# Hybrid decoder trunk: the order of weight units where one expert ends and the next begins

**Trace summary.** How to read it: one execution, slowest core, us unless ns; L and a number is a source line. 1 busy time by engine, 2 the same in 40 slices (tenths; PEclk the granted TensorE clock), 3 DMA queues, 4 the chain that set the end, 5 groups by cost and what they waited for, 6 DMA issues and landing times.

```text
span 1346.8 us, 18649 instructions
## 1 busy us (share of the span) xinstructions
PE 1296.4 (96%) x6348; PEld 1071.2 (80%) x6348; DVE 994.2 (74%) x950; ACT 810.9 (60%) x801; POOL 45.8 (3%) x90
## 2 busy tenths in 40 slices
PE   8999899999899998999999999999999999999996
PEld 7988778888688877887887887887887887887885
DVE  5645754444454476988988988988988988988886
ACT  4354443333445444777777777777777777777774
POOL 3101100000100100000000000000000000000000
PEclk9997999999899989999999999999999999999998
DMA  9722255557453232998998999999998999997990
GB/s 323 253 84 94 79 173 187 187 187 250 141 170 112 95 139 80 341 367 308 356 366 310 352 366 309 353 366 311 351 366 307 356 366 309 352 366 256 346 367 38
DMA packets 265867, 351.37 MB, mean 261 GB/s; under 512 B 11748, under 2 KB 230884, under 8 KB 265828
## 3 DMA queue, kind: packets, MB, share of 16 engines
q1 hardware_dynamic: 264820, 347.19, 75.7%
q0 software_dynamic: 1008, 3.67, 0.8%
HBM read 349.77 MB, written 1.05 MB: 260 GB/s over the span
## 4 chain that ended last, share of the span: by engine, by line
PE 94%; DVE 3%; ACT 2%; issue 1%; DMA 0%; POOL 0%; DVEq 0%; POOLq 0%; ACTq 0%
PE psum L1313 28%; PE psum L1314 27%; PE psum L1315 27%; PE psum L1552 2%; PE psum L1340 2%; PE psum L1443 1%; PE psum L1343 1%; PE psum L1296 1%; PE psum L1628 1%; PE psum L1627 1%; PE psum L1637 1%; PE psum L1658 1%; PE psum L1657 0%; DMA gain<-in_mix_norm 0%; DVE rows L859 0%
## 5 line engine op out<-in xcount | busy, mean ns | idle before, releaser
L848 DVE TENSOR_TENSOR w_low<-raw,w_high 128x2048 fp32r<-128x2048 f32 x329 | 752.9, 2293 | 171.3 <-ACT w_high L543 170.9
L543 ACT ACTIVATE w_high<-raw 128x2048 fp32r<-128x2048 f32 x329 | 628.7, 1914 | 116.5 <-PE psum L1315 116.5
L1313 PE MATMUL psum<-w_high,act_high 128*128 128x512 f32 x1008 | 403.3, 400 | 4.2 <-DVE act_low L866 3.1
L1315 PE MATMUL psum<-w_high,act_low 128*128 128x512 f32 x1008 | 395.0, 392 | 0.0
L1314 PE MATMUL psum<-w_low,act_high 128*128 128x512 f32 x1008 | 393.4, 390 | 0.0
L1313 PEld LDWEIGHTS psum<-w_high,act_high 128*128 128x128 f32 x1008 | 189.8, 188 | 41.6 <-DVE act_low L866 3.8
L1315 PEld LDWEIGHTS psum<-w_high,act_low 128*128 128x128 f32 x1008 | 189.6, 188 | 41.2
L1314 PEld LDWEIGHTS psum<-w_low,act_high 128*128 128x128 f32 x1008 | 190.1, 189 | 36.8
L1313 PE MATMUL psum<-w_high,hid_high 128*128 128x512 f32 x440 | 175.3, 398 | 9.7 <-DVE hid_low L1130 9.7
L1314 PE MATMUL psum<-w_low,hid_high 128*128 128x512 f32 x440 | 175.4, 399 | 0.0
L1315 PE MATMUL psum<-w_high,hid_low 128*128 128x512 f32 x440 | 172.8, 393 | 0.0
(11 more groups left out here) (197 smaller groups left out, 924.7 us busy)
## 6 DMA issues: line engine op xcount, KB each, us to landing
raw<-in_moe_w_gate SPq DMA_DIRECT2D x176, 512.0 KB, 4.4
raw<-in_moe_w_up SPq DMA_DIRECT2D x176, 512.0 KB, 5.5
raw<-in_moe_w_down SPq DMA_DIRECT2D x88, 1024.0 KB, 5.6
raw<-in_w_in SPq DMA_DIRECT2D x24, 1024.0 KB, 8.9
raw<-in_dense_w_gate SPq DMA_DIRECT2D x22, 512.0 KB, 3.7
raw<-in_dense_w_up SPq DMA_DIRECT2D x22, 512.0 KB, 4.7
raw<-in_dense_w_down SPq DMA_DIRECT2D x11, 1024.0 KB, 4.7
raw<-in_w_out SPq DMA_DIRECT2D x8, 1024.0 KB, 5.5
```

The lines of the kernel that those rows point to most:

```text
L543: act.activation(w_high[:, split, :], raw[:, slot, :], ACT.Copy).then_inc(high_done, 1)
L848: dve.tensor_tensor(w_low[:, split, :], raw[:, slot, :], w_high[:, split, :].bitcast(F32), ALU.subtract).then_inc(low_done, 1)
L1313: pe.matmul(dst, lhs_high, rhs_high, start=first, stop=False)
L1315: return pe.matmul(dst, lhs_low, rhs_high, start=False, stop=last)
```

**Timings so far.**

| what | value |
|---|---|
| time, median of 3 | 1349.67 us (1349.09 to 1350.91) |
| span of the profiled execution | 1346.8 us |
| PE, DVE, ACT busy | 1296.4, 994.2, 810.9 us (96, 74, 60%) |
| one high copy on ACT (L543), one low subtract on DVE (L848) | 1914 ns, 2293 ns, 329 of each |
| chain that ended last | PE 94%, DVE 3%, ACT 2% |
| PE idle until `hidden` was there (L1552) | 10.0 us, 9 times |
| PE idle until `hid_low` was there (L1313) | 9.7 us, 9 times |

**Task.**

```python
D_FF = ((8 * D_MODEL // 3 + 127) // 128) * 128      # 2816
def _swiglu(u, w_gate, w_up, w_down):
    hid = jax.nn.silu(jnp.einsum('bsd,df->bsf', u, w_gate)) * jnp.einsum('bsd,df->bsf', u, w_up)
    return jnp.einsum('bsf,fd->bsd', hid, w_down)
...
    y = combine[..., 0:1] * _swiglu(u, w_gate[0], w_up[0], w_down[0]).astype(jnp.float32)
    for e in range(1, N_EXPERTS):
        y = y + combine[..., e:e + 1] * _swiglu(u, w_gate[e], w_up[e], w_down[e]).astype(jnp.float32)
```

**Modification.** At the boundary of two experts the order of the units becomes: next expert's first half, last down unit, next expert's second half. The scatter follows the second half. The split work on ScalarE and VectorE is put in the same order of units, and on VectorE the next expert's first multiply (gated times up) goes ahead of the four adds into `resid`. The dense layer keeps its order.

```diff
@@ DMA queue @@
-                down_unit(down, LAST, STEPS - 1)
+                down_unit(down, LAST, STEPS - 1, base + 1)
@@ ScalarE, ffn_steps, last step @@
-                unit_high(2, number + 3, LAST, 1)
-                silu(number, count)
-                if following:
-                    following(0)
-                x_part()
+                if blocks > 1 or not following:
...
+                else:
+
+                    following(0)
+                    silu(number, count)
+                    x_part()
+                    unit_high(3, number + 4, LAST, 1)
                 hid(count)
                 if following:
                     following(1)
@@ ScalarE, expert @@
-                        high(slot, need(slot, 1, n + 1), base + (FFN_UNITS + i), (split0 + i) % SPLITS)
+                        at = i if i else -1
+                        high(slot, need(slot, 1, n + 1), base + (FFN_UNITS + at), (split0 + at) % SPLITS)
...
-                            act.wait_ge(used, base + FFN_UNITS)
+                            act.wait_ge(used, base + (FFN_UNITS + (0 if last else 1)))
@@ VectorE, ffn_steps @@
-                mul(first_step)
+                if blocks > 1:
+                    mul(first_step)
                 unit_low(3, base + 3, RING_A[1])
                 hid(first_step)
...
+                    following(0)
+                    mul(count)
+                    x_part()
+                    unit_low(3, number + 4, LAST)
+                    hid(count)
+                    following(1)
@@ VectorE, expert @@
+                def first_mul(n):
+
+                    dve.wait_ge(activated, STEPS + n * STEPS + 1)
+                    dve.wait_ge(hid_turned, STEPS + n * STEPS)
+                    dve.tensor_tensor(hidden[:, 0:1, :], gated[:, 0:1, :], psum[:, 0:1, 256:512],
+                                      ALU.mult).then_inc(hidden_done, 1)
...
                     if not last:
                         following(2)
+                        first_mul(n + 1)
 
                     for m, (half, t, g) in enumerate(SCATTER):
@@ TensorE, ffn_steps @@
-                down(FFN_UNITS - 1, base + (FFN_UNITS - 1), first_step + (STEPS - 1), False, True)
+                if next_begun:
+
+                    next_begun()
+                    down(FFN_UNITS, base + FFN_UNITS, first_step + (STEPS - 1), False, True)
+                else:
+                    down(FFN_UNITS - 1, base + (FFN_UNITS - 1), first_step + (STEPS - 1), False, True)
@@ TensorE, expert @@
-                    if not last:
+                    def next_begun():
                         pe.wait_ge(x_high_done, n * 2 + 4)
                         pe.wait_ge(x_low_done, n * 2 + 4)
-                        gate_up_part(0, 0, base + FFN_UNITS)
-
+                        gate_up_part(0, SPLITS - 1, base + (FFN_UNITS - 1))
+
+                    ffn_steps(base, STEPS + n * STEPS, 1, split0, nothing if last else lambda: gather(n + 1),
+                              nothing if last else lambda: turn_x(n + 1), None if last else next_begun)
                     if last:
                         keep_warm(5)
+                    else:
+                        gate_up_part(1, 1, base + (FFN_UNITS + 1))
                     pe.wait_ge(give_done, n + 1)
                     for half, t, g in SCATTER:
...
-                    if not last:
-                        gate_up_part(1, 1, base + (FFN_UNITS + 1))
```

More of the change, by code:

```diff
@@ L739, in ffn_steps @@
                 number, count = base + 3 * (STEPS - 1) - 1, first_step + STEPS - 1
-                unit_high(2, number + 3, LAST, 1)
-                silu(number, count)
-                if following:
+                if blocks > 1 or not following:
+                    unit_high(2, number + 3, LAST, 1)
+                    silu(number, count)
+                    if following:
+                        following(0)
+                    x_part()
+                else:
                     following(0)
-                x_part()
+                    silu(number, count)
+                    x_part()
+                    unit_high(3, number + 4, LAST, 1)
                 hid(count)
@@ L1151, in ffn_steps @@
                 number, count = base + 3 * (STEPS - 1) - 1, first_step + STEPS - 1
[L1152 to L1156, removed]
-                    following(0)
-                    if blocks == 1:
-                        following(1)
+                if blocks > 1 or not following:
+                    unit_low(2, number + 3, LAST)
+                    mul(count)
+                    x_part()
+                    hid(count)
+                    if following:
+                        following(0)
+                else:
+                    following(0)
+                    mul(count)
+                    x_part()
+                    unit_low(3, number + 4, LAST)
+                    hid(count)
+                    following(1)
             def nothing():
@@ L1246, in following @@
                     def following(i):
-                        low((*FIRST, RING_A[0])[i], base + (FFN_UNITS + i), (split0 + i) % SPLITS)
+                        at = i if i else -1
+                        low((*FIRST, RING_A[0])[i], base + (FFN_UNITS + at), (split0 + at) % SPLITS)
                     ffn_steps(base, STEPS + n * STEPS, 1, split0, begun, x_part, None if last else following)
@@ L1272, in experts @@
                 low_x(n0)
+                first_mul(n0)
                 with dve.Fori(0, EXPERTS - 1) as e:
@@ L1555, in channel, with ffn_steps @@
                 return gate_up_blocks, gate_up_part, gate_up, down, turn
-            def ffn_steps(base, first_step, blocks, split0, in_step_before, in_last_step):
+            def ffn_steps(base, first_step, blocks, split0, in_step_before, in_last_step, next_begun=None):
                 _, _, gate_up, down, turn = channel(blocks, split0)
@@ L1641, in expert @@
                 def expert(n, base, last):
-                    ffn_steps(base, STEPS + n * STEPS, 1, split0, nothing if last else lambda: gather(n + 1),
-                              nothing if last else lambda: turn_x(n + 1))
-                    if not last:
+                    def next_begun():
                         pe.wait_ge(x_high_done, n * 2 + 4)
                         pe.wait_ge(x_low_done, n * 2 + 4)
-                        gate_up_part(0, 0, base + FFN_UNITS)
+                        gate_up_part(0, SPLITS - 1, base + (FFN_UNITS - 1))
+                    ffn_steps(base, STEPS + n * STEPS, 1, split0, nothing if last else lambda: gather(n + 1),
+                              nothing if last else lambda: turn_x(n + 1), None if last else next_begun)
                     if last:
                         keep_warm(5)
+                    else:
+                        gate_up_part(1, 1, base + (FFN_UNITS + 1))
                     pe.wait_ge(give_done, n + 1)
```

**Forecast.** The prediction took TensorE to bound the expert stage. Each of 7 boundaries would lose 0.75 us to a new wait and 0.3 us to VectorE's backlog, 7 us slower in sum: 1356.5 us, range 1345 to 1361.

**Outcome.** Run time stayed within half a per cent, up by 0.24%.

| kernel | median | runs |
|---|---|---|
| before | 1349.11 us (1348.16 to 1350.91) | 11 |
| after | 1352.07 us (1350.73 to 1355.07) | 11 |

The ratio is 1.0024, 95% interval 1.0016 to 1.0033: the change makes the kernel slower by 2.2 to 4.5 us. The profiled execution of after spans 1349.3 us, that of before 1346.8 us, with TensorE's granted clock at 0.988 and 0.986, so the clock does not explain the difference.

A forecast was written before the change was run, and what follows sets the result against it.

The forecast's parts named there:

- main mechanism: At each expert boundary, VectorE does the four adds before the next unit's low subtract, so TensorE waits 1.8 us.
- sign: Whole kernel: slower by over 0.2%, chance 0.70; within 0.2%, 0.13; faster by over 0.2%, 0.17.
- The old waits: TensorE at 7 boundaries: about 1.0 us for hid_low nearly vanishes; 1.1 us for first hidden becomes 1.0 us.
- The new wait: At each boundary, TensorE wants VectorE's late subtract at 741.3, ready near 743.1: a wait of 1.8 us.
- the two terms of the sum: 0.75 us later at each boundary plus about 0.3 us at the next turn, times 7: 7 us slower.
- The first term: TensorE at each boundary: the new wait of 1.8 us leaves it 0.75 us later than before.
- The second term: At TensorE's next turn, the VectorE backlog, with two take masks behind it, costs about 0.3 us more.
- The strongest way to the other side: VectorE reaches the adds earlier, its subtract is in time, both old waits go: near 1336 us; faster, chance 0.17.

**Why the prediction was right in its main mechanism and its sign, and more than twice too large in size.**

**The main cause.** The kernel got slower, 1352.07 us against 1349.11, because the four adds of an expert's result on VectorE (2.72 us at each of 7 boundaries), which before lay in front of a multiply that was waiting for ScalarE anyway, came to lie in a backlog that TensorE waits for. The number that shows it: leaving these adds out took the changed kernel from 1352.07 to 1338.72 us (0.9929 of the kernel before, interval 0.9911 to 0.9947), and left the kernel before where it was, 1349.98 us (1.0009, 0.9999 to 1.0018). The backlog has two halves. VectorE first stands idle for 2.26 us, since the last down unit, and with it `y`, the expert's result that ScalarE and VectorE split, comes later; then it has 15.6 us of work without a gap. With one unit's split (1.9 us on ScalarE, 2.3 us on VectorE) moved into the idle time of these two engines, the kernel took 1343.20 us; how much of this is due to either engine was not parted. With only the subtract that TensorE waits for put ahead of the adds it took 1351.78 us, as the wait just moved one unit on.

**The old waits.** The prediction said that TensorE stood about 1.0 and 1.1 us at each boundary, for the low part of the last hidden block and for the next expert's first hidden block, and that the change would nearly remove the first and leave 1.0 us of the second. The first is gone from the list of waits: the down unit began right behind the gate/up unit, 0.24 us after that one's last matmul, which is the step between two units without a wait. The second came down from 1.10 to 0.53 us, about half of the 1.0 us that was forecast to stay. Not on the list, but in the starts: the gate/up unit put in begins 0.47 to 0.50 us behind the turn of the last hidden block where a unit in the loop begins 0.13 us behind it, some 0.3 us at each boundary; here it needs the low part of the new `x`, which VectorE finished at 725.89 of the trace after, and the unit began at 726.12, which fits but was not tested. That the idle sums look alike (2.12 us a boundary before, 2.16 after) while the expert is 0.54 us longer comes in part from this gap. The other part, about 0.2 us, is in matmuls that begin a little farther apart behind a stop; why was not tested.

**The new wait.** Forecast: VectorE's late subtract makes TensorE wait 1.8 us for the unit behind the next expert's third. Measured: 1.63 us of idle time at all 7 boundaries, with the releaser and the place that were named. The forecast counts from start to start, and so counted the wait is 1.78 us (741.92 less 739.91 and the 0.23 us from one matmul to the next). It came out right although both of its ends were placed too late, by 0.35 and 0.4 us.

**The step that failed: the two terms of the sum.** The new wait "leaves the boundary 0.75 us later than before", and "the VectorE backlog ... costs about 0.3 us more at the next turn": 1.05 us at each of 7 boundaries, 7 us. Measured on the starts of TensorE's work: 0.35 us later at the unit that waited, the next expert's fourth, and 0.19 us more by the third turn, 0.54 us in all, 3.8 us at 7 boundaries; the medians are 2.96 us apart (interval 2.2 to 4.5).

The first term was a small difference of large ones, and the sum placed the whole chain about 0.4 us late. The two traces are 0.81 us apart at the turn of the new `x`; with this added, the rows of the changed kernel can be held against the times forecast:

| event | forecast | measured |
|---|---|---|
| start of the second copy of `y` on ScalarE | 732.95 | 732.78 |
| start of the silu | 737.3 | 736.89 |
| start of the turn of the next expert's first block | 738.25 | 737.90 |
| end of VectorE's late subtract | 743.1 | 742.68 |

So 0.17 us stood at the copy of `y` already. The rest came behind it: the sum had added whole durations along two in-order queues, and the rows overlap. ScalarE's second `y` copy, 731.97 + 0.60 = 732.57, is followed by the high copy at 732.47; VectorE's subtract, 734.41 + 2.29 = 736.70, by the multiply at 736.62. That is some 0.08 to 0.1 us at each link, and 0.24 us over the links from the `y` copy to the silu. The Trainium skill, page "Perfetto Trace Analysis", section "Optimizing Scalar/DVE Operations", says that the fixed access cost of a ScalarE or VectorE instruction looks about twice as long in the profiled latency as the engine is busy with it, since "the write-acknowledgement half overlaps with the next instruction"; these rows agree that there is such an overlap.

The second term, 0.3 us from VectorE's backlog and the two masks for gathering tokens (`take`) behind it, is near the 0.19 us measured, but by luck: TensorE's list has no wait at the second turn. Some 0.13 us of the 0.19 lie in the unit that waited, whose first two matmuls begin 0.34 us apart (741.92, 742.26) and not 0.23, and 0.05 us behind the second turn. Why was not tested.

**The strongest way to the other side** was that the adds would come early enough for the subtract behind them, both old waits would be gone, and the kernel would take 1336 us. The adds came 0.4 us earlier than placed, and TensorE still waited 1.63 us for that subtract. A time near 1336 us came only with the adds left out, 1338.72 us, and there 0.53 us of the old wait was still left at each boundary.

**What to carry to other kernels.**

Before filling a gap of the bound engine by reordering its work, lay out what the feeding engines do in the same stretch, each with its in-order queue: work that was free, because the next item waited for something anyway, stops being free when that item comes earlier. When a boundary moves later on one engine, look for idle time that this opens on the others, and move work that is ready into it; on two engines at once that was worth 1.2 us a boundary here, where the reorder alone had lost 0.5 us. Where an effect is the small difference of large terms, take the spacing from start to start in the rows, not the sum of durations.

**What the runs showed of the hardware.**

On ScalarE and VectorE an item's duration is slightly longer than its spacing to the next in a full queue. VectorE's subtract of 128x2048 fp32 has 2.29 us, and the item behind it begins 2.20 to 2.21 us after its start (734.41 to 736.62, 739.97 to 742.17 in the kernel with its work moved); two in a row have 4.49 us, not 4.58. On ScalarE two high copies in a row have 3.71 us, where one has 1.91. The Trainium skill, page "VectorE: DVE Perf Modes", section on the TRN2 errata, gives (N+151)/0.96 ns for an fp32 add of two tensors, 2291 ns for N = 2048; the trace agrees with 2293 ns for the duration of this subtract, and its spacing in a full queue is shorter than that.

A full queue on VectorE shows up in TensorE's list of waits as a wait for whatever stands at its end: `w_low` of a gate/up unit in the changed kernel, `w_low` of a down unit when the subtract was put ahead of the adds. The name of the releaser alone would have pointed to the subtract, which was as fast as before, 2.29 us.
